# A fifth buffer set for the expert weights of the last layer

## The edit

In layer 1 the expert weights go round in five places instead of four. The fifth for gate and up is `mod[:, 0:2]`, the modulation's scale and shift, and the fifth for down is `x[:, 2:4]`, the context's rows; nothing reads either in layer 1 once the second norm's rows are modulated, and SyncE waits for that (`s_h`). Expert n takes place n mod 5 and so waits for the pair of expert n - 5; before, pair q waited for pair q - 2. The arrival semaphores of pairs are three instead of two. The down weights of expert 4 are issued right after its gate and up weights; after that the order of issue is as before. Layer 0 stays with four places.

```diff
+        extra_gu = mod[:, 0:2, :, :].rearrange("p a b n -> p (a b n)").rearrange("p (u k n) -> p u k n", u=2, k=KD)
+        extra_dn = x[:, 2:4, :].rearrange("p f n -> p (f n)").rearrange("p (f n) -> p f n", f=2)
+        gu5 = [gu[0][0], gu[0][1], gu[1][0], gu[1][1], extra_gu]
+        dn5 = [dn[0][0], dn[0][1], dn[1][0], dn[1][1], extra_dn]
+
+        def gu_of(l, q, e):
+            return gu5[(2 * q + e) % 5] if l == DEPTH - 1 else gu[q % 2][e]
+
+        def gu_here(l, q, b):
+            if l == DEPTH - 1:
+                return s_gu[q % 3][b], 64 * (q // 3 + 1 + (PAIRS // 2 if q % 3 < 2 else 0))
+            return s_gu[q % 2][b], 64 * (q // 2 + 1)
...
             def load_gu(l, q, e):
-                m = PAIRS * l + q
-                j = m % 2
+                back = 5 if l == DEPTH - 1 else 4
                 for b in range(2):
-                    if q >= 2:
-                        sp.wait_ge(s_gu_used[b], m - 1)
-                    expert_gu(l, 2 * q + e, gu[j][e], b, s_gu[j][b])
+                    if 2 * q + e >= back:
+                        sp.wait_ge(s_gu_used[b], PAIRS * l + (2 * q + e - back) // 2 + 1)
+                    expert_gu(l, 2 * q + e, gu_of(l, q, e), b, gu_here(l, q, b)[0])
+
+            def load_dn(l, q, es=range(2)):
+                back = 5 if l == DEPTH - 1 else 4
+                for e in es:
+                    if 2 * q + e >= back:
+                        sp.wait_ge(s_dn_used, PAIRS * l + (2 * q + e - back) // 2 + 1)
+                    sp.dma_start(dn_of(l, q, e), dram["moe_w_down"][l, 2 * q + e]...).then_inc(dn_here(l, q)[0], 16)
...
                 sp.wait_ge(s_sumsq, norm_base(l, 1) + NQ[l])
                 load_dn(l, 1)
+                if l == DEPTH - 1:
+                    sp.wait_ge(s_h, norm_base(l, 1) + NQ[l])
                 for q in range(2, PAIRS):
                     load_gu(l, q, 0)
+                    if q == 2 and l == DEPTH - 1:
+                        load_dn(l, q, [0])
                     load_gu(l, q, 1)
                     if q > 2:
-                        load_dn(l, q - 1)
+                        load_dn(l, q - 1, [1] if q == 3 and l == DEPTH - 1 else range(2))
                 load_dn(l, PAIRS - 1)
```

More of the change, by code:

```diff
@@ L221, in build, with dn_of, dn_here @@
               for b in (wring[:, 2, :], tail_buf[:, 0:4096])]
+        extra_gu = mod[:, 0:2, :, :].rearrange("p a b n -> p (a b n)").rearrange("p (u k n) -> p u k n", u=2, k=KD)
[4 more added lines that the diff above has]
+            return gu5[(2 * q + e) % 5] if l == DEPTH - 1 else gu[q % 2][e]
+        def dn_of(l, q, e):
+            return dn5[(2 * q + e) % 5] if l == DEPTH - 1 else dn[q % 2][e]
+        def gu_here(l, q, b):
+            if l == DEPTH - 1:
+                return s_gu[q % 3][b], 64 * (q // 3 + 1 + (PAIRS // 2 if q % 3 < 2 else 0))
+            return s_gu[q % 2][b], 64 * (q // 2 + 1)
+        def dn_here(l, q):
+            if l == DEPTH - 1:
+                return s_dn[q % 3], 32 * (q // 3 + 1 + (PAIRS // 2 if q % 3 < 2 else 0))
+            return s_dn[q % 2], 32 * (q // 2 + 1)
         def unit_view(n):
@@ L253, in build @@
         s_normw = sem("s_normw")
-        s_gu = [[sem(f"s_gu{j}_{b}") for b in range(2)] for j in range(2)]
-        s_dn = [sem(f"s_dn{j}") for j in range(2)]
+        s_gu = [[sem(f"s_gu{j}_{b}") for b in range(2)] for j in range(3)]
+        s_dn = [sem(f"s_dn{j}") for j in range(3)]
         s_ones = sem("s_ones")
@@ L493, in load_gu @@
             def load_gu(l, q, e):
-                m = PAIRS * l + q
-                j = m % 2
+                back = 5 if l == DEPTH - 1 else 4
                 for b in range(2):
-                    if q >= 2:
-                        sp.wait_ge(s_gu_used[b], m - 1)
-                    expert_gu(l, 2 * q + e, gu[j][e], b, s_gu[j][b])
[L502 to L508, removed]
+                    if 2 * q + e >= back:
[6 more added lines that the diff above has]
+                        sp.wait_ge(s_dn_used, PAIRS * l + (2 * q + e - back) // 2 + 1)
+                    sp.dma_start(dn_of(l, q, e), dram["moe_w_down"][l, 2 * q + e].rearrange("(p f) n -> p f n", f=2)).then_inc(dn_here(l, q)[0], 16)
             def load_experts(l):
@@ L1064, in up @@
                     v = 2 * q + c
-                    m = PPG * gg + q
+                    pair = PPG * g + q
                     if items is SHORT and k == 3:
@@ L1074, in up @@
                         if kk % 4 == 0:
-                            pe.wait_ge(s_gu[m % 2][kk // 4], 64 * (m // 2 + 1))
+                            pe.wait_ge(*gu_here(l, pair, kk // 4))
                         for e in range(2):
@@ L1078, in up @@
                             last = T.matmul(ps[half, i % 2, :].rearrange("p (u n) -> p u n", u=2), slot_hT[:, v, kk, half],
-                                            gu[m % 2][e][:, :, kk, :], start=(kk == 0), stop=(kk == KD - 1),
+                                            gu_of(l, pair, e)[:, :, kk, :], start=(kk == 0), stop=(kk == KD - 1),
                                             tile_position=(0, HALF * e))
@@ L1118, in down @@
                         pe.sem_inc(s_heT_ps, 2)
-                    pe.wait_ge(s_dn[m % 2], 32 * (m // 2 + 1))
+                    pe.wait_ge(*dn_here(l, pair))
                     if ended(gg, items, k, 2) > 0:
@@ L1127, in down @@
                                                 heT_buf[:, i % 2, f * P + HALF * e:f * P + HALF * (e + 1)],
-                                                dn[m % 2][e][:, f, half * 512:(half + 1) * 512],
+                                                dn_of(l, pair, e)[:, f, half * 512:(half + 1) * 512],
                                                 start=(f == 0), stop=(f == 1), tile_position=(0, HALF * e))
```

## The program it belongs to

```python
D_MODEL, DEPTH, N_EXPERTS, N_GROUPS, TOP_K, D_EXPERT = 1024, 2, 16, 4, 2, 256
for l in range(DEPTH):
    need_ctx = l < DEPTH - 1
    h_l = modulate(rmsnorm(x, norm1_w[l]), sh1, sc1)
    h_c = modulate(rmsnorm(xc, norm1_w[l]), csh1, csc1)
    o_c, o_l = mixing_sublayer(h_c, h_l, ...)       # conv, retention, latent attention
    x = x + g1 * o_l
    h_l = modulate(rmsnorm(x, norm2_w[l]), sh2, sc2)
    x = x + g2 * grouped_moe(h_l, router_w, router_bias, moe_w_gate[l], moe_w_up[l], moe_w_down[l])
    if need_ctx:
        ...                                          # the same for xc
return rmsnorm(x, final_norm_w)

def grouped_moe(t, ...):                             # gates: two experts of one group for each token
    for e in range(N_EXPERTS):
        he = silu(t @ w_gate[e]) * (t @ w_up[e])
        out = out + gates[:, e:e + 1] * (he @ w_down[e])
```

## Where the time went without the edit

| | |
|---|---|
| median of three runs | 1141.48 us |
| profiled execution | 1144.0 us, span 1142.2 us, granted clock 0.908 |
| TensorE busy | 945.7 us (83% of the span) |
| VectorE, ScalarE, GpSimd busy | 363.5, 217.2, 109.5 us |
| main queue of DMA (q1) | 203.21 MB, 48.3% of 16 engines' span |
| software queue (q0), ScalarE's (q10) | 29.36 MB, 12.72 MB |
| expert matmuls of layer 1 | from 949.46 us to about 1112.7 us of the span |

### Profiler output for the unedited kernel

One profiled execution on the slowest core, in us unless ns is written; L12 is line 12 of the kernel. 1 busy time (PEld: TensorE's weight loads), 2 busy tenths in 40 slices (PEclk: granted clock), 3 DMA queues, 4 the chain that ended last, 5 costly groups with the idle time before them and its releaser, 6 DMA issues.

```text
span 1142.2 us, 10792 instructions
## 1 busy us (share of the span) xinstructions
PE 945.7 (83%) x4074; PEld 460.5 (40%) x4074; DVE 363.5 (32%) x740; ACT 217.2 (19%) x464; POOL 109.5 (10%) x198
## 2 busy tenths in 40 slices
PE   4799998977889896799989869998778947986773
PEld 1355555454443353233333238665434432322221
DVE  1420178246642326121111043157163241201012
ACT  0210212335430110011100122122532010010011
POOL 1100000004400003000000030011021010000001
PEclk9899999778999987799989989998788966999896
DMA  8922579100753556778989753343039273789983
GB/s 297 376 75 74 180 287 397 31 1 1 261 200 127 187 195 247 259 286 306 352 324 418 254 189 125 124 161 122 0 113 359 78 279 111 259 310 399 385 342 129
DMA packets 84706, 246.21 MB, mean 216 GB/s; under 512 B 6768, under 2 KB 17648, under 8 KB 80288
## 3 DMA queue, kind: packets, MB, share of 16 engines
q1 hardware_dynamic: 72688, 203.21, 48.3%
q0 software_dynamic: 8064, 29.36, 6.9%
q10 hardware_dynamic: 3888, 12.72, 2.8%
HBM read 213.30 MB, written 31.98 MB: 215 GB/s over the span
## 4 chain that ended last, share of the span: by engine, by line
PE 65%; DMA 12%; DVE 9%; issue 5%; ACT 3%; SPq 3%; POOL 2%; DVEq 0%; POOLq 0%; ACTq 0%
PE ps L720 15%; PE ps L1078 13%; PE ps L1126 6%; DMA wring<-in_ada_w 5%; PE ps L998 5%; PE ps L700 4%; PE ps L660 4%; PE ps L1054 2%; SPq L490 2%; DMA mla_buf<-in_moe_w_up 2%; PE ps L672 2%; DMA wring<-in_moe_w_down 2%; PE ps L1229 2%; PE ps L935 1%; PE ps L952 1%
## 5 line engine op out<-in xcount | busy, mean ns | idle before, releaser
L1078 PE MATMUL ps<-wring,hT_buf 128*64 128x512 f32 x384 | 185.0, 625 | 7.8 <-DMA mla_buf<-in_moe_w_up 7.3
L720 PE MATMUL ps<-wring,hT_buf 128*128 128x384 f32 (+3 forms) x576 | 176.4, 466 | 0.0
L720 PEld LDWEIGHTS ps<-wring,hT_buf 128*128 128x128 f32 x576 | 107.0, 192 | 67.8 <-issue 5.5
L1078 PE MATMUL ps<-dec_buf,hT_buf 128*64 128x512 f32 x192 | 94.0, 639 | 8.0 <-DMA wring<-in_moe_w_up 4.8
L1078 PE MATMUL ps<-mla_buf,hT_buf 128*64 128x512 f32 x192 | 91.1, 611 | 0.0
L2034 DVE COPY hT_buf<-ps 128x512 f32<-128x512 f32 x48 | 33.2, 692 | 160.6 <-PE ps L1054 158.1
L1078 PEld LDWEIGHTS ps<-wring,hT_buf 128*64 128x64 f32 x384 | 51.4, 143 | 53.5 <-issue 50.6
L660 PE MATMUL ps<-wring,c_pad 128*32 128x512 f32 x384 | 51.8, 664 | 25.5 <-DMA wring<-in_ada_w 25.5
L1054 PE MATMUL ps<-ident,tokens 128*128 128x128 f32 x192 | 37.8, 326 | 39.3 <-DMA tokens<-slots 17.4
L1774 DVE SCALAR_TENSOR_TENSOR work<-work,conv_vec 128x512 f32<-128x512 f32 (+1 forms) x120 | 63.9, 615 | 0.0
L998 PE MATMUL ps<-wring,hT_buf 128*128 128x512 f32 x144 | 63.8, 592 | 0.0
(11 more groups left out here) (225 smaller groups left out, 1146.5 us busy)
## 6 DMA issues: line engine op xcount, KB each, us to landing
wring<-in_ada_w SPq DMA_DIRECT2D x24, 2048.0 KB, 8.5
wring<-in_moe_w_gate SPq DMA_DIRECT2D x32, 512.0 KB, 8.8
wring<-in_moe_w_up SPq DMA_DIRECT2D x32, 512.0 KB, 9.7
wring<-in_moe_w_down SPq DMA_DIRECT2D x16, 1024.0 KB, 16.2
tokens<-slots POOLq DMA_DIRECT2D x32, 512.0 KB, 5.7
tail_buf<-in_moe_w_down SPq DMA_DIRECT2D x16, 1024.0 KB, 14.1
wring<-in_w_in SPq DMA_DIRECT2D x8, 1536.0 KB, 12.6
slots<-work ACTq DMA_DIRECT2D x24, 512.0 KB, 6.7
```

The costliest lines, as they stand in the source:

```text
L720: last = T.matmul(ps[:, 4 + j % 2, cols], hT[:, k, tok(t)], w[:, k, cols], start=(k == 0), stop=(k == KD - 1))
L1078: last = T.matmul(ps[half, i % 2, :].rearrange("p (u n) -> p u n", u=2), slot_hT[:, v, kk, half], gu[m % 2][e][:, :, kk, :], start=(kk == ...
```

## Timing with the edit

Run time stayed within half a per cent, down by 0.48%.

The changed kernel takes 1134.05 us (median of 20 runs, 1126.6 to 1138.96) and the kernel before 1138.55 us beside it (20 runs, 1132.83 to 1143.62). The ratio is 0.9952, with a 95% interval of 0.9935 to 0.9969: 5.5 us faster, 3.5 to 7.4 by that ratio, which is not the quotient of the medians; these differ by 4.5 us. The profiled execution took 1137.27 us, with a span of 1135.4 us and a granted clock of 0.906; TensorE was busy for 944.7 us (83%). All lines behind the diff have moved: L490 is now L512, L508 is L528, L1054 is L1078, L1078 is L1102, L1126 is L1150 and L1229 is L1253.

What follows compares the result with a forecast made beforehand. Layer 1's expert stage was taken as bound by TensorE in its first half and weight transfers in its second. Terms -5.1 - 1 + 2 gave about -4 us, to 1137.5 us, range 1130 to 1143.5.

Steps and rivals of the forecast that it cites:

- the step that failed: DMA gap ahead of 1025 us: it ends when TensorE has used pair 2, which the change does not bring earlier.
- What bounds the stage: Layer 1's expert stage: second half bound by weight transfers at 413 to 419 GB/s, first half by TensorE.
- 5.1 us: Full stretch ending the stage: 5.1 us off, as expert 8's 2.10 MB of gate and up weights go before pair 2's release.
- About 1 us from the smaller gap near 1065 us: Smaller gap near 1065 us in the expert stage: it may close as well, for about 1 us more gain.
- 2 us against it: Stage start: expert 4's extra 3.15 MB runs on beside scatter and first token tile, delaying TensorE's start by an estimated 2 us.
- The sum: Whole kernel: -5.1 - 1 + 2, about -4 us, to 1137.5 us.
- The way to the slower side: Stage start: shared engines double scatter and token tile times, TensorE starts 7 us later at half clock; 1144 us.

## Afterwards

### Why the prediction was right, and where it was not

The sixteen experts of layer 1 run in eight pairs, 0 to 7, and four groups of two pairs. A pair's buffers are released when TensorE has used them. Below, the stretch is the time from the first weight transfer that waits for pair 2's release to the end of the last down matmul.

The main cause of the gain: in the stretch the DMA engines are full, and TensorE waits for weights in it. With five places the 2.10 MB of expert 8's gate and up weights go ahead of pair 2's release instead of behind it. The weight queue then has 25.69 MB left instead of 27.79, and the stretch takes 80.0 us instead of 87.6. Moving that one expert's gate and up weights, with every other wait as before, gave a ratio of 0.9963 (0.9937 to 0.9988) to the kernel before; all five places with the old waits gave 0.9992 (0.9967 to 1.0018). It is not the only way to the gain: with that expert's weights held back and all the rest of the change kept, the ratio was 0.9953 (0.9924 to 0.9982), the changed kernel's within the noise. Its trace has TensorE at pair 2's release 4.1 us sooner after pair 1's than before, by the wait told under the step that failed.

- **What bounds the stage: right in the main.** The prediction had the second half bound by transfers and the first by TensorE. From 1035 to 1100 us the 5 us windows move 401 to 425 GB/s before, apart from 261 and 383 in the two from 1065 us, and 392 to 426 in the changed kernel. But transfers and TensorE lie close together at the end: with expert 8 held back, and with expert 4 fetched no earlier, the last 51 and 35 us of the stretch went through TensorE.
- **"5.1 us", from 2.10 MB at 413 GB/s: right.** From pair 2's release to the up matmuls of pair 5, which wait for the weights behind it, it takes 35.0, 35.7 and 35.7 us in the three kernels with expert 8's weights behind the release (the kernel before, the one with the old waits, and the one with expert 8 held back), and 29.6, 29.7 and 30.0 in the three with them ahead: 5.7 us between the means. It was also right that expert 4's 3.15 MB do not count in full. With expert 4 fetched no earlier than before, and the rest of the change kept, the ratio is 0.9949 (0.9928 to 0.9970), no worse than the whole change.
- **About 1 us from the smaller gap near 1065 us: somewhat undersized.** From pair 5's up matmuls to the end the stretch fell by 2.2 us. In the three kernels in which the DMA engines dip there, to between 246 and 282 GB/s in a window of 5 us (the kernel before, the one with the old waits, the one with only expert 8 moved), this part takes 52.4 us in the mean, in the three without the dip 50.9: 1.5 us.
- **2 us against it: right in size, and half right in place.** The scatter's end took 5.33 us instead of 3.50 after its last issue. The first token tile, named beside it, took 3.63 us as before. In the three experiments without the early fetch the scatter was back at 3.5 us, and in the one with it it took 5.06. The reason given was a misreading, so the size is in part luck: a backlog of weights did not last until 941 us in the kernel before. It was gone at 930 us, and what filled the engines from 935 to 941 us was the scatter itself. The window from 930 us, and the only queue that moved anything from 930 to 941.7 us:

```profile
930.00:935.00 5.00, 4.61 (x9) 2.02 (x9) 4.20 (x24) 0.00 (x0) 1.47 (x2) 0.55 0.00 2
```

```profile
q0 software_dynamic: 576, 2.10, 45.5%
```

- **The step that failed: that the change "does not bring earlier" the release of pair 2.** From pair 1's release to pair 2's it took 25.6 us instead of 28.1. TensorE stands still at the boundary of two groups, where it reads a flag and branches, and that wait was 2.76 us instead of 3.63. Behind the longer wait the down matmuls also ran at half clock at first (4.96 us instead of 3.58 for sixteen); the length of the wait alone does not decide that, since at a later boundary waits of 2.76 and 2.86 us were followed by it too. So the release kept pace with the late start and a little more. It is also why holding expert 8 back did not lose the whole gain: that wait fell to 1.13 us there, with the DMA engines idle, and pair 2's release came 4.1 us sooner after pair 1's.
- **The sum: right by size, with terms that partly offset.** The forecast was -4 us, counted from a median of three runs, 1141.48 us, to 1137.5 us. In 20 runs the kernel before took 1138.55 us, and the change measured -5.5 us (-3.5 to -7.4), to 1134.05 us. The two traces alone give more for the stage, -8.4 us. They are single executions, and the unchanged part ahead of the stage differs by 3.6 us the other way. Why the traces show more than 20 runs do is left open.
- **The way to the slower side**, scatter and token tile both doubled, did not come: 1.8 us in place of 7.

### What to carry to other kernels

Most of what the deeper prefetch gave here is what it took out of the stretch in which the transfers never stop for long. Count the bytes left behind the release at which that stretch begins, before and after, and divide by the full rate; the bytes that fit into some earlier idle time are not the measure. Five places with one earlier wait, for one expert's gate and up weights, did nearly as much as the earlier waits for all (0.9963 and 0.9952, not told apart by the times). The count is not the whole of it: with those bytes back behind the release a gain of the same size came another way, through a shorter wait of TensorE. Bytes that are sent early go beside something, so see which small transfer on the chain shares the engines with them.

### What the runs showed of the hardware

TensorE's wait at one branch followed a small transfer in the DMA queue of instructions (q8). At one boundary of the groups, the same place of the program in six traces, the wait was 1.13 us in the one trace where the DMA engines were idle, and 2.76 to 3.76 us in the five where their share was 1.00 or above: 3.63 and 3.76 with the old order of transfers, 2.76, 2.84 and 2.93 with the new ones. In all six it ended 2.8 to 2.9 us after q8 had moved 0.02 MB. In the kernel before, that transfer lies 0.8 us behind the start of the wait at 1010.99 us, with weights and results beside it:

```profile
q1 hardware_dynamic: 185, 1.35, 88.9%
q10 hardware_dynamic: 59, 0.18, 12.1%
q8 instruction: 1, 0.02, 1.7%
```

Where it lies, from windows of 0.1 us, and what TensorE did:

```
us                        q8 moved at   wait began   wait ended
before                      1011.8        1010.99      1014.61
changed kernel              1016.2        1016.34      1019.10
expert 8 held back          1005.4        1007.11      1008.24
expert 8 alone moved        1011.7        1011.68      1014.52
expert 4 not early          1008.4        1008.30      1011.23
waits of before             1007.6        1006.68      1010.44
```

So how long TensorE stood still went with how late that transfer was. The Trainium skill, in "Runtime: NRT & Kernel Launch", section "Instruction fetch mechanics", says that a taken branch to code outside the pages held forces a fetch by DMA before the engine goes on. These rows fit that: a transfer of instructions precedes the end of all six waits by the same time. That full engines are what delays the transfer was not tried by itself. They do not make a wait at every branch: at the next boundary in the kernel before, at 1045.11 us, TensorE goes on without one while the engines' share is 1.00 (401 GB/s) in the window from 1045 us.

The four indirect transfers of the scatter were also slowed by weights beside them, by 1.6 to 1.8 us (5.06 and 5.33 us after the last issue against 3.49 to 3.51), while the plain 512 KB read of tokens right behind them hardly was (3.63 and 3.76 us against 3.57 to 3.65). By then the backlog was ending: the engines' share is 0.42 in the window from 945 us of the changed kernel.
